# Unnormalised inputs for two blocks behind each norm, and a limit of four weight chunks under way

### What is the reference?

```python
def layer_norm(x, g, b):
    mu = jnp.mean(x, axis=-1, keepdims=True)
    var = jnp.mean(jnp.square(x - mu), axis=-1, keepdims=True)
    return (x - mu) * lax.rsqrt(var + LN_EPS) * g + b

def short_conv_mixer(x, w_in, conv_w, conv_b, w_out):
    b_gate, c_gate, hval = jnp.split(x @ w_in, 3, axis=-1)
    return (b_gate * causal_dwconv(c_gate * hval, conv_w, conv_b)) @ w_out

def conv_glu_ffn(x, w_up, conv_w, conv_b, w_down):
    g, u = jnp.split(causal_dwconv(x @ w_up, conv_w, conv_b), 2, axis=-1)
    return (jax.nn.silu(g) * u) @ w_down

for l in range(2):
    m = attn_pool_mixer(x, ...) if l == 0 else short_conv_mixer(x, ...)
    x = layer_norm(ALPHA * x + m, mix_ln_g[l], mix_ln_b[l])
    f = conv_glu_ffn(x, ffn_w_up[l], ffn_conv_w[l], ffn_conv_b[l], ffn_w_down[l])
    x = layer_norm(ALPHA * x + f, ffn_ln_g[l], ffn_ln_b[l])
```

### What does the change do?

Four parts, in one diff. (1) Behind the first three norms, two blocks (`LAZIES`) multiply `zg`, the sum before the norm times the norm's gain, in place of `x`; two extra columns of the input, gain and bias, give each output row the sums that the correction needs. `corrected` then multiplies by the token's scale, adds shift times the gain sum, adds the bias sum and masks the halo, on VectorE, from PSUM into `u`. (2) The moments and the spreading of scale and shift go in between the chunks of these two blocks; the third block waits for `x`. (3) The last two chunks of the first three projections are both done for the first half of the outputs, and then for the second half. (4) From chunk 17 of the first up layer on, a load waits until the chunk four places ahead of it has landed.

```diff
+FLIGHT = 4
+LAZY = 2
+TZ = T + 2
+FREE = FIRST["up0"] + 16
...
             def load(c):
...
+                if c >= FREE:
+
+                    was = c - FLIGHT
+                    if PLAN[was] == "x":
+                        sp.wait_ge(x_loaded[was // 2], 16)
+                    else:
+                        sp.wait_ge(loaded[SLOT[was]], 16 * LAP[was])
...
+            def spreads(n):
+                act.wait_ge(cast_done, n + 1)
+                act.activation(spread[:, :, NORM_FROM[n]:T],
+                               ps[:, CAST, 0:2 * T].rearrange("p (a n) -> p a n", n=T)[:, :, NORM_FROM[n]:T],
+                               ACT.Copy).then_inc(spread_ready, 1)
...
             def norm(n):
...
+                    if n < 3:
+                        dve.wait_ge(z_ready, 2 * n + j + 1)
+                        dve.tensor_tensor(zg[:, part, at:T], z[:, part, at:T],
+                                          table[:, c + 4 * j:c + 4 * j + 4].unsqueeze(2).to_broadcast([P, 4, T - at]),
+                                          ALU.mult).then_inc(zg_ready, 1)
...
+            def corrected(g):
+
+
+                n, i, at = LAZIES.index(g) // LAZY, LAZIES.index(g), FROM[g]
+                b = i % LAZY
+                dve.wait_ge(chunk_done, BLOCK_DONE[g])
+                dve.wait_ge(spread_ready, n + 1)
+                dve.tensor_copy(of_lazy[:, b, :, :], banked(g)[:, :, T:TZ])
+                dve.tensor_tensor(u[:, b, :, at:T], banked(g)[:, :, at:T],
+                                  spread[:, 0, at:T].unsqueeze(1).to_broadcast([P, 4, T - at]), ALU.mult
+                                  ).then_inc(lazy_step, 1)
+                dve.wait_ge(lazy_step, 3 * i + 1)
+                for k in range(4):
+                    made = dve.scalar_tensor_tensor(u[:, b, k, at:T], spread[:, 1, at:T], of_lazy[:, b, k, 0:1],
+                                                    u[:, b, k, at:T], ALU.mult, ALU.add)
+                made.then_inc(lazy_step, 1)
+                dve.wait_ge(lazy_step, 3 * i + 2)
+                dve.tensor_tensor(u[:, b, :, at:T], u[:, b, :, at:T],
+                                  of_lazy[:, b, :, 1:2].to_broadcast([P, 4, T - at]), ALU.add).then_inc(lazy_step, 1)
+                dve.wait_ge(lazy_step, 3 * i + 3)
+                dve.tensor_tensor(u[:, b, :, at:HALO], u[:, b, :, at:HALO],
+                                  halo_mask[:, at:HALO].unsqueeze(1).to_broadcast([P, 4, HALO - at]), ALU.mult
+                                  ).then_inc(u_ready, 1)
...
             def project(n, order, ready):
...
+                ends = (last - 1, last) if n < 3 else (last,)
+                for i in ends:
+                    wait_chunk(c0 + i)
+                    ready(order[i])
+                    made = half(i, 0)
+                made.then_inc(half_done, 1)
+                for i in ends:
+                    half(i, 1).then_inc(chunk_done, 1)
...
+                    if g in LAZIES:
+                        def weighted(k):
+                            if g == g0 and k % 4 == 0:
+                                pe.wait_ge(zg_ready, 2 * n + k // 4 + 1)
+                            return zg[:, k, at:TZ]
+
+                        def between(i):
+                            if g == g0 and i in (1, 2):
+                                moments(n, i - 1)
+                            if g == g0 + 1 and i == 0:
+                                cast(n)
+
+                        rows(BLOCK_CHUNK[g], dst, TZ, weighted, between)
+                        continue
+                    if g == g0 + LAZY and n is not None:
+                        pe.wait_ge(x_ready, n + 1)
+                    rows(BLOCK_CHUNK[g], dst, TZ, lambda k: x[:, k, at:T])
```

More of the change, by code:

```diff
@@ L100, in trunk_program @@
         ones = sb("ones", [P, P])
+        diag = sb("diag", [P, 2, T])
         mask_b = sb("mask_b", [P, SEQ], BF16)
         small = sb("small", [P, 64])
-        diag = sb("diag", [P, 2, T])
         inv_count = pt[:, HEADS - 1, :, :]
@@ L115, in trunk_program @@
         short = kt_flat[:, 2 * DC * T:3 * DC * T].rearrange("p (k n) -> p k n", n=T)
+        spread = kt_flat[:, 3 * DC * T:(3 * DC + 2) * T].rearrange("p (a n) -> p a n", n=T)
+        zg = pt[:, :, :, :].rearrange("p a b n -> p (a b n)")[:, 0:DC * TZ].rearrange("p (k n) -> p k n", n=TZ)
         conv = view(0, 2, 4)
@@ L119, in trunk_program @@
         ch = view(16, 2, 2)
+        u = view(20, 2, 4)
         neg_max, prob_sum, prob_inv = small[:, 0:8], small[:, 8:16], small[:, 16:24]
-        mean, mean_sq, neg_var, var_eps, rstd = (small[:, 24 + i:25 + i] for i in range(5))
+        neg_mean, mean_sq, neg_var, var_eps, rstd = (small[:, 24 + i:25 + i] for i in range(5))
         moments = small[:, 24:26]
-        neg_half, mean_col = small[:, 29:30], small[:, 30:31]
+        neg_half, mean_cols = small[:, 29:30], small[:, 30:32]
         halo_mask = small[:, 32:32 + HALO]
+        of_lazy = small[:, 40:40 + 8 * LAZY].rearrange("p (b i a) -> p b i a", b=LAZY, a=2)
         loaded = [sem(f"loaded{i}") for i in range(RING)]
@@ L165, in trunk_program @@
         rstd_ready = sem("rstd_ready")
+        zg_ready = sem("zg_ready")
         diag_ready = sem("diag_ready")
         cast_done = sem("cast_done")
+        spread_ready = sem("spread_ready")
         scaled = sem("scaled")
         shifted = sem("shifted")
+        lazy_step = sem("lazy_step")
+        u_ready = sem("u_ready")
         gained = sem("gained")
@@ L191, in trunk_program @@
         GATED = [g for g in range(BLOCKS) if KIND[g] == "glu"]
+        LAZIES = [g for g0 in (UP0, CH0, UP1) for g in range(g0, g0 + LAZY)]
         FROM = [0] * FFN_BLOCKS + [2] * CH_BLOCKS + [4] * (B_BLOCKS + FFN_BLOCKS)
@@ L203, in trunk_program, with banked, made_by @@
         NORM_FROM = (0, 2, 4, HALO)
+        def banked(g):
+            return ps[:, g % BANKS, 0:4 * TZ].rearrange("p (a n) -> p a n", n=TZ)
+        def made_by(g):
+            return u[:, LAZIES.index(g) % LAZY, :, :] if g in LAZIES else banked(g)
         block = ctx.enter_context(nc.Block())
@@ L244, in _ @@
             pool.memset(ones[:, :], 1.0).then_inc(consts, 1)
-            pool.memset(mean_col, 1.0 / D).then_inc(consts, 1)
+            pool.memset(mean_cols[:, 0:1], -1.0 / D).then_inc(consts, 1)
+            pool.memset(mean_cols[:, 1:2], 1.0 / D).then_inc(consts, 1)
             pool.memset(neg_half, -0.5).then_inc(consts, 1)
@@ L304, in ffn @@
                 for g in range(g0, g0 + FFN_BLOCKS):
-                    act.wait_ge(chunk_done, BLOCK_DONE[g])
+                    if g in LAZIES:
+                        act.wait_ge(u_ready, LAZIES.index(g) + 1)
+                    else:
+                        act.wait_ge(chunk_done, BLOCK_DONE[g])
                     if GLU[g] >= 2:
@@ L310, in ffn @@
                     for i in range(4):
-                        made = act.activation(conv[:, GLU[g] % 2, i, at:T], ps[:, g % BANKS, i * T + at:(i + 1) * T],
+                        made = act.activation(conv[:, GLU[g] % 2, i, at:T], made_by(g)[:, i, at:T],
                                               ACT.Identity, scale=col(COLUMN[g] + 8 + i), bias=col(COLUMN[g] + 12 + i))
@@ L316, in ffn @@
                 silu(g)
+            def spreads(n):
[3 more added lines that the diff above has]
+                               ACT.Copy).then_inc(spread_ready, 1)
             squares(0)
+            spreads(0)
             ffn(UP0)
             squares(1)
+            spreads(1)
             for g in range(CH0, B0):
[L322 to L327, removed]
+                if g not in LAZIES:
+                    act.wait_ge(chunk_done, BLOCK_DONE[g])
+                    if g >= CH0 + LAZY + 2:
+                        act.wait_ge(ch_ready, g - CH0 - 1)
+                    act.activation(c_sb[:, g % 2, :, 2:T], made_by(g)[:, 0:2, 2:T], ACT.Copy).then_inc(c_ready, 1)
                 act.wait_ge(ch_ready, g - CH0 + 1)
@@ L333, in _ @@
             squares(2)
+            spreads(2)
             ffn(UP1)
@@ L343, in _ @@
         def _(dve):
-            dve.wait_ge(consts, 5)
+            dve.wait_ge(consts, 6)
             dve.wait_ge(place_loaded, 16)
@@ L418, in norm @@
             def norm(n):
-                at = NORM_FROM[n]
-                r = T - at
+                at, c = NORM_FROM[n], COL_LN + n * 2 * DC
+                wide = [P, DC, T - at]
                 if n == 0:
                     dve.wait_ge(own_loaded, 16)
+                    dve.wait_ge(o_done, 1)
+                if n < 3:
+                    dve.tensor_copy(zg[:, :, T:TZ], table[:, c:c + 2 * DC].rearrange("p (a k) -> p k a", a=2))
                 for j in range(2):
@@ L432, in norm @@
                                              ALU.mult, ALU.add).then_inc(z_ready, 1)
+                    if n < 3:
+                        dve.wait_ge(z_ready, 2 * n + j + 1)
+                        dve.tensor_tensor(zg[:, part, at:T], z[:, part, at:T],
```

(106 more changed lines are left out.)

### Where does the old version spend its time?

The page is one execution under the profiler, slowest core; times in us unless marked ns, Lnnn a source line. Parts: engine busy times, 40 slices in busy tenths (PEclk is TensorE's granted clock), DMA queues, the critical chain, the costliest instruction groups (busy, mean ns, idle before and its releaser), DMA issues.

```text
span 394.3 us, 13202 instructions; the slowest of 8 cores (384.0 to 394.3 us)
## 1 busy us (share of the span) xinstructions
PE 304.9 (77%) x6160; PEld 254.8 (65%) x6160; DVE 93.1 (24%) x342; ACT 58.6 (15%) x168; POOL 3.6 (1%) x14
## 2 busy tenths in 40 slices
PE   5999999999859787676866349667749495679992
PEld 2444844447859787676866349667649495679991
DVE  0021333530142223321200041210042312315003
ACT  1001202221003231311100001210001313123001
POOL 1000000000000000000000000000000000000000
PEclk9888888888757778886989756988977979989995
DMA  7999999986948999999999724999975999960001
GB/s 214 308 345 332 327 319 333 339 302 209 268 143 246 306 335 332 340 299 321 305 342 330 265 79 150 311 310 349 327 268 153 315 325 343 336 246 6 5 3 27
DMA packets 29622, 102.66 MB, mean 260 GB/s; under 512 B 4352, under 2 KB 4480, under 8 KB 29568
## 3 DMA queue, kind: packets, MB, share of 16 engines
q1 hardware_dynamic: 29568, 101.82, 78.6%
HBM read 101.55 MB, written 0.26 MB: 258 GB/s over the span
## 4 chain that ended last, share of the span: by engine, by line
PE 58%; issue 35%; DVE 3%; ACT 1%; DMA 1%; POOL 0%; POOLq 0%; SPq 0%; ACTq 0%; DVEq 0%
PE ps L522 35%; PE ps L590 9%; PE ps L544 8%; PE ps L564 1%; PE ps L645 1%; PE ps L646 1%; DVE x L454 1%; DMA raw<-stream 1%; PE ps L626 1%; PE ps L575 1%; DVE kt L446 1%; DVE kt L449 1%; PE ps L649 1%; POOL small L250 0%; DVE kt L430 0%
## 5 line engine op out<-in xcount | busy, mean ns | idle before, releaser
L522 PE MATMUL ps<-x,raw 128*64 128x66 f32 (+2 forms) x3584 | 136.8, 248 | 52.1 <-issue 40.8
L522 PEld LDWEIGHTS ps<-x,raw 128*64 128x64 f32 x3584 | 133.2, 160 | 55.7 <-issue 44.0
L522 PE MATMUL ps<-h,raw 128*64 128x68 f32 (+3 forms) x1920 | 65.0, 232 | 16.6 <-issue 16.6
L522 PEld LDWEIGHTS ps<-h,raw 128*64 128x64 f32 x1920 | 63.5, 146 | 17.8 <-issue 17.8
L311 ACT ACTIVATE v<-ps,table 128x68 f32<-128x68 f32 (+1 forms) x88 | 28.6, 406 | 125.4 <-PE ps L522 125.4
L468 DVE SCALAR_TENSOR_TENSOR v<-ps,table,v 128x68 f32<-128x68 f32 (+1 forms) x88 | 19.1, 279 | 102.7 <-ACT v L311 102.7
L544 PE MATMUL ps<-xt,raw 128*128 128x512 f32 x64 | 33.4, 693 | 4.3 <-DMA raw<-stream 4.3
L590 PE MATMUL ps<-raw,xt 128*128 128x512 f32 x64 | 34.6, 704 | 0.0
L544 PEld LDWEIGHTS ps<-xt,raw 128*128 128x128 f32 x64 | 14.1, 222 | 22.7 <-issue 18.4
L590 PEld LDWEIGHTS ps<-raw,xt 128*128 128x128 f32 x64 | 13.9, 222 | 17.1 <-issue 16.9
L473 DVE SCALAR_TENSOR_TENSOR v<-ps,table,v 128x68 f32<-128x68 f32 (+1 forms) x88 | 19.1, 280 | 0.8
(11 more groups left out here) (69 smaller groups left out, 102.3 us busy)
## 6 DMA issues: line engine op xcount, KB each, us to landing
raw<-stream SPq DMA_DIRECT2D x187, 512.0 KB, 8.2
xt<-stream SPq DMA_DIRECT2D x3, 512.0 KB, 9.3
xt<-stream SPq DMA_DIRECT2D x2, 256.0 KB, 3.9
raw<-stream SPq DMA_DIRECT2D x2, 256.0 KB, 4.4
own<-own_in SPq DMA_DIRECT2D x1, 344.0 KB, 12.7
wpool<-wpool_in SPq DMA_DIRECT2D x1, 256.0 KB, 17.5
out<-x SPq DMA_DIRECT2D x2, 128.0 KB, 2.1
table<-table_in SPq DMA_DIRECT2D x1, 228.0 KB, 17.9
```

The source lines that it names most:

```text
L522: made = pe.matmul(dst[half:half + HALF, j * T:j * T + n] if n <= T else dst[half:half + HALF, j * TU:j * TU + n], raw[:, SLOT[c], at + j ...
```

### What were the times without the change?

| | |
|---|---|
| time, median of 3 runs | 393.14 us (389.08 to 393.62) |
| the profiled execution | 395.89 us, span 394.3 us (core 5; the other cores 384.0 to 393.2) |
| TensorE busy | 304.9 us (77%), mean granted clock 0.826 |
| VectorE, ScalarE busy | 93.1 us, 58.6 us |
| bytes moved by DMA | 102.66 MB, 260 GB/s over the span |
| first norm: end of the projection to the next block | 103.39 to 114.02 us |
| second norm | 225.63 to 237.03 us |
| third norm | 286.76 to 296.38 us |
| last product of the last projection, last moments | 382.8 us, 385.3 us |
| last 35 weight loads issued | 285.4 to 345.8 us |
| loads' waits for TensorE, in total | 225.3 us in 142 waits |

### What was predicted before the run?

The prediction took TensorE, not the bytes, to bound the stretch behind the attention. From 393 us it took 15 for the norms and 20 for the limit of four: 358 us, range 337 to 378 us.

### Did it help?

The edit saved 5.7% of the run time.

The change took 368.5 us (median of 3 runs, 368.15 to 369.84) where the kernel before takes 393.14 us: a ratio of 0.943, with an interval of 0.929 to 0.957. Timed again on another chip beside the kernel before it took 364.94 us against 387.91 us, a ratio of 0.939 (0.932 to 0.946). In the first profile of the change the cores of one die were about 1% longer than those of the other; the profile of the second timing, where they were even, is used wherever two lengths are compared closely.

The account below looks back on a forecast made before the run.

Parts of the forecast that it names:

- TensorE, and not the bytes, bounds the stretch behind the attention: Behind the attention: in the second norm the stream falls to 93 GB/s because the ring is full; TensorE sets the time.
- the norms cost 31.6 us: At three norms holding TensorE 10.6, 11.4 and 9.6 us: two blocks cover most, some 20 us saved, net 15.
- the gaps of "issue": On TensorE, 57.4 us in gaps every 127 or so products: waits for its own instruction packets, queued behind weights.
- the limit of four would save 20 us: In the loaded stretch: loads land in 6.3 us, a 127-product cycle falls from 6.7 to near 6, some 30 cycles.
- VectorE's corrections hide: In the blocks behind the norms: corrections of about 2.5 us a block, by estimate, hide behind four banks.
- the time ends slower if the limit starves the stream: In the weight stream: at 10.5 us a load, 148 chunks end near 450 us; chance of slower by over 2%: 0.03.

### Why was the prediction right, and which of its terms was wrong?

The prediction was 358 us, with a range of 337 to 378 us, and the kernel took 368.5 us. The main cause of the gain is that three norms are covered by work on TensorE. With that part alone the kernel took 376.8 us, against 391.9 us for the kernel before on the same chip (0.965). TensorE's waits for the norms, 11.2 us for the normalised input and 7.3 us for the scale and shift, fell to 2.8 us in all. The limit of four loads under way brings the rest: alone 0.986, and together with the norms the kernel takes 0.939 to 0.943 of the time before.

- That TensorE, and not the bytes, bounds the stretch behind the attention was right. When the stream ends in the change, the weights of 30 chunks lie in the ring unused, and TensorE takes another 29 us for them.
- That the norms cost 31.6 us from projection to next block, of which 20 would be saved and 5 given back to instructions that idle time had fetched ahead, net 15: right in its net. The ratio of the norms alone makes 14 us. Both parts were set somewhat too large, and these errors cancel: the waits taken away are about 16 us, and the gaps' sum went from 50 to 54 us (medians of the cores). That the idle time had fetched instructions ahead fits this rise, but no run separates it.
- That the gaps of "issue" (time in which an engine waited for nothing that the profile shows) are waits for TensorE's own instructions, which queue behind weights: right. In the kernel before, every such gap over 0.3 us, 213 on the eight cores, ends 1.0 to 1.6 us after the end of a packet of instructions. In a stretch with the stream there are six packets of instructions and six gaps for 765 products. Without the stream six packets bring no gap for some 704 products. The cycle of 128 products follows the number of loads under way, 6.7 us with no limit, 6.4 with four, 5.75 with three, 5.0 with two, and hardly depends on how fast the products run.
- That the limit of four would save 20 us, as a cycle of 6.7 us would come down to near 6: wrong in size, and this is the step that failed. The prediction took 0.7 us off the cycle for 1.9 us off the time to land (8.2 to 6.3 us). That time did fall by so much, from 8.7 us to 6.7 us beside the covered norms, but the cycle only from 6.72 to 6.44 us (6.37 in the other profile of the change). Of a cycle 2.4 us are the packet itself (1.0 us) and the start of TensorE behind it (1.4 us), and with the limit they stayed; the time until the packet starts fell only from 4.3 to 4.0 us. Taking 0.28 to 0.35 us off some 33 cycles between 110 and 320 us makes 9 to 12 us; the medians against the norms alone give 376.8 - 368.5 = 8 us, across two chips, the ratios, each to the kernel before on its own chip, 9 to 10 us, and the limit alone took 5.7 us off (0.977 to 0.996 of the time). Four loads are still a full stream: the GB/s of the last up layer are 332 with the limit and 331 without.
- That VectorE's corrections hide was right: in both profiles of the change TensorE never waits for a bank. A correction takes 2.1 us (120.94 to 123.08 us in the first profile of the change, core 2), where 2.5 us were estimated. TensorE's waits for the normalised input, which comes ahead of the corrections and behind two blocks, are at most 1.0 us.
- That the time ends slower if the limit starves the stream: it did not with four, 318 GB/s or more on every core in the last up layer (290 to 312 us, both profiles). It does with fewer. With at most three loads under way the kernel took 386.3 us and with two 461.6 us, as the stream fell to about 267 and 210 GB/s.

Sum: 393 - 14 - 10 = 369 us, measured 368.5 us; predicted 393 - 15 - 20 = 358 us. The miss is the limit's term, within the range.

What stays open: TensorE's mean granted clock was 0.93 in four executions of the change, and 0.86 to 0.90 in those of the kernel before on the same chip. On another chip neither part alone raised it: 0.84 to 0.86 with the limit alone and 0.84 to 0.88 with the norms alone, beside 0.86 to 0.89 in the kernel before (the norms with three loads under way had 0.89 to 0.90). The last 952 products of the norms alone take 32.4 us on core 5 and in the change 29.5 us on core 1 (8.70 + 23.65 and 7.68 + 21.82 us), at a mean granted clock of 0.81 and of 1.00, so a part of what I put down to the limit may be the clock. It isn't all: cycles whose products took under 4.3 us, that is fast ones alone, last 6.61 us with the norms alone and 6.37 us in the change. Why the clock was higher in the full change is not shown. Nor was the new order of the last two chunks of a projection, a part of the norms' cover, tried by itself.

### What carries over to other kernels?

A long unrolled kernel with small products fetches its instructions through the same DMA as its weights: gaps of "issue" after a fixed number of instructions, in the middle of a chunk as well, are packets of instructions, and they end where the stream ends. Judge them by the length of a whole cycle, not by the gap, since faster products mostly make the gap longer. Fewer loads under way shorten the cycle but soon starve the stream, four kept the stream full here, and three already cost 18 us; so take engine waits out first, and measure the limit in single steps.

### What did the hardware show that was not expected?

- The time to land does not fall in proportion to the loads under way. With at most four, three and two of 512 KB it is 6.7, 5.9 and 5.0 us, so each load less takes off only 0.8 or 0.9 us, and the rate falls from 313 (4 x 0.524 MB / 6.7 us) to 267 and 210 GB/s.
- A float32 product 128 output rows wide costs more than two of 64. On 68 columns 32 wide ones took 3.76 us, 118 ns each, while 128 of the narrow ones on 66 columns took 3.95 us, 31 ns each, that is 62 ns for two. TensorE, busy without a gap, then stayed at the lower of its two clock levels (granted clock 0.50, 1.2 GHz) for 110 us and more, at some 213 ns a product, while 704 narrow products, also without a gap, ran at the full 1.00. Before it fell, at the full 1.00 and then a mean of 0.87, it had run one-column products and runs of 32 and 16 of the wide ones around the third norm.
- Much of what faster products win, the wait for the next instructions takes back. In the profiled execution of the kernel before, cycles of 128 products whose products took 1.9 us more lasted 0.23 us more, and cores 4 and 6, with TensorE busy for 299.2 and 309.0 us, have spans of 386.3 and 385.7 us.
- From the end of a packet of 256 instructions to the next product of a waiting TensorE it is 1.4 us, with two, three, four and more loads under way alike (medians of 1.39 to 1.42 us).
